# A second weight unit rounded behind the norm's square root instead of ahead of it

## The diff under test

The second unit of each next stage (`SECOND`) leaves the last step of the FFN and the output stage. ScalarE rounds it inside `norm`, behind the square root (and behind the load of the Silu table at norms 0, 2, 3 and 5); VectorE takes its remainder behind the last chunk of the norm. The two loops of the output stage are written out. At norm 0 the rounding moves from behind the norm into it.

```diff
 # ScalarE, ffn: pair
-                        if not last or u < 2 or f < 3:
+                        if not last or u < 2 or f < 3 and u == 2:
                             split(n + u + 2, ...)
 # ScalarE, norm
                 nc.scalar.activation(rowt[:, 1, :], rowt[:, 0, :], ACT.Sqrt).then_inc(std_ready, 1)
                 if k in NORM_OF:
                     nc.scalar.preload_act_table(ACT.Silu)
+                split(SECOND[k], 1)
                 if k == 4:
 # ScalarE, out_stage
-                with act.Fori(0, 2) as i:
-                    for u in range(2):
-                        squares(4 * stage + 2 * i + u, 2 * i + u)
-                        split(first + 2 * i + u + 2, u)
+                for q in range(4):
+                    squares(4 * stage + q, q)
+                    if q < 3:
+                        split(first + q + 2, q % 2)
 # ScalarE, start
             norm(0)
-            split(1, 1)
 # VectorE, norm
                     remainder(c)
                     if c + 2 < KD:
                         scaled(c + 2)
+                lower(SECOND[k], 1)
                 if k == 4:
 # VectorE, ffn: pair
-                        if not last or u < 2 or f < 3:
+                        if not last or u < 2 or f < 3 and u == 2:
                             lower(n + u + 2, ...)
 # VectorE, out_stage
-                with dve.Fori(0, 2) as i:
-                    ln = Links(i, 2, 2)
-                    for u in range(2):
-                        pair_update(third, 2 * i + u, 4 - 4 * u, first + 2 * i + u, ln)
-                        lower(first + 2 * i + u + 2, u)
-                    ln.end()
+                for q in range(4):
+                    pair_update(third, q, 4 - 4 * (q % 2), first + q, link)
+                    if q < 3:
+                        lower(first + q + 2, q % 2)
 # VectorE, start
             norm(0, True)
-            lower(1, 1)
 # constants
+SECOND = [1, IN0 + 1, FFN01 + 1, FFN10 + 1, IN1 + 1, FFN11 + 1]
```

## The program it belongs to

```python
def modulate(x, g, shift, scale):
    return rmsnorm(x, g) * (1 + scale) + shift

def ffn_half(x, g, shift, scale, gate, w1, w2):
    a, b = jnp.split(modulate(x, g, shift, scale) @ w1, 2, axis=-1)
    return x + 0.5 * gate * ((jax.nn.silu(a) * b) @ w2)
...
        xp = xp + mp[5] * op
        xs = xs + ms[5] * os_
```

## Baseline

| what | value |
|---|---|
| time, median of 3 runs | 1856.25 us |
| profiled execution: time, span | 1853.55 us, 1851.7 us |
| mean granted clock of TensorE | 0.915 |
| busy: PE, DVE, ACT | 1619.2, 852.8, 699.6 us |
| chain that ended last, by engine | PE 75%, DVE 11%, DMA 5%, ACT 4%, issue 3% |
| the same by line: L1618, L1620, L1619 of PE | 18%, 17%, 17% |
| the same: L2108 of PE | 1% |
| 1 MB loads of `raw` for the FFN, issue to landing | 5.1 us median of 88 |

### Profiler output for the unedited kernel

One profiled execution on the slowest core, in us unless ns is written; L12 is line 12 of the kernel. 1 busy time (PEld: TensorE's weight loads), 2 busy tenths in 40 slices (PEclk: granted clock), 3 DMA queues, 4 the chain that ended last, 5 costly groups with the idle time before them and its releaser, 6 DMA issues.

```text
span 1851.7 us, 31841 instructions
## 1 busy us (share of the span) xinstructions
PE 1619.2 (87%) x11834; PEld 1452.5 (78%) x11834; DVE 852.8 (46%) x1226; ACT 699.6 (38%) x856; POOL 150.4 (8%) x262
## 2 busy tenths in 40 slices
PE   4699999896799999699998898999884566699997
PEld 1499988795799998599998897888773344699996
DVE  0344433676444443444443432443375565444442
ACT  1433333332333333333332344665454443333332
POOL 6000000622020000000000001222100000000000
PEclk9899999898899999799999698999797666899998
DMA  9676688341366778567645443344404444234543
GB/s 256 210 241 225 198 261 259 100 152 44 114 196 205 228 231 267 182 211 228 212 143 182 125 148 92 98 116 164 181 1 127 128 140 127 91 113 159 161 152 98
DMA packets 278097, 304.05 MB, mean 164 GB/s; under 512 B 9929, under 2 KB 270129, under 8 KB 277896
## 3 DMA queue, kind: packets, MB, share of 16 engines
q1 hardware_dynamic: 273744, 287.55, 49.5%
q0 software_dynamic: 4288, 15.60, 2.5%
HBM read 299.92 MB, written 11.92 MB: 168 GB/s over the span
## 4 chain that ended last, share of the span: by engine, by line
PE 75%; DVE 11%; DMA 5%; ACT 4%; issue 3%; SPq 0%; DVEq 0%; POOL 0%; ACTq 0%; POOLq 0%
PE ps L1618 18%; PE ps L1620 17%; PE ps L1619 17%; PE ps L1843 7%; PE ps L1641 4%; DMA ada<-in_ada_w_dram 2%; DMA raw<-in_ffn_w_dram 2%; PE ps L2012 2%; PE ps L1827 2%; DVE wL L1066 2%; DVE smallS L1477 1%; ACT wH L702 1%; PE ps L1997 1%; PE ps L1940 1%; PE ps L2108 1%
## 5 line engine op out<-in xcount | busy, mean ns | idle before, releaser
L1618 PE MATMUL ps<-hH,wL 128*128 128x288 f32 x1824 | 557.9, 306 | 37.3 <-DVE hL L1123 22.2
L1066 DVE TENSOR_TENSOR wL<-raw,wH 128x2048 fp32r<-128x2048 f32 (+2 forms) x178 | 369.7, 2077 | 449.0 <-ACT wH L702 449.0
L702 ACT ACTIVATE wH<-raw 128x2048 fp32r<-128x2048 f32 (+2 forms) x178 | 309.9, 1741 | 642.3 <-PE ps L1620 535.1
L1619 PE MATMUL ps<-hL,wH 128*128 128x288 f32 x1824 | 545.9, 299 | 0.0
L1620 PE MATMUL ps<-hH,wH 128*128 128x288 f32 x1824 | 544.1, 298 | 0.0
L1618 PEld LDWEIGHTS ps<-hH,wL 128*128 128x128 f32 x1824 | 348.6, 191 | 60.1 <-issue 39.2
L1620 PEld LDWEIGHTS ps<-hH,wH 128*128 128x128 f32 x1824 | 350.8, 192 | 0.0
L1619 PEld LDWEIGHTS ps<-hL,wH 128*128 128x128 f32 x1824 | 350.5, 192 | 0.2
L1618 PE MATMUL ps<-hidH,wL 128*128 128x288 f32 x704 | 212.2, 301 | 6.3 <-DVE wL L1066 6.2
L1619 PE MATMUL ps<-hidL,wH 128*128 128x288 f32 x704 | 207.6, 295 | 0.0
L1620 PE MATMUL ps<-hidH,wH 128*128 128x288 f32 x704 | 207.4, 295 | 0.0
(11 more groups left out here) (352 smaller groups left out, 1684.8 us busy)
## 6 DMA issues: line engine op xcount, KB each, us to landing
raw<-in_ffn_w_dram SPq DMA_DIRECT2D x88, 1024.0 KB, 5.1
ada<-in_ada_w_dram SPq DMA_DIRECT2D x72, 1024.0 KB, 5.2
raw<-in_ffn_w_dram SPq DMA_DIRECT2D x32, 768.0 KB, 4.7
raw<-in_ffn_w_dram SPq DMA_DIRECT2D x32, 640.0 KB, 5.6
craw<-in_cache_cmp_kv_dram SPq DMA_DIRECT2D x64, 256.0 KB, 3.5
raw<-in_nsa_w_in_dram SPq DMA_DIRECT2D x10, 1024.0 KB, 5.3
raw<-in_even_w_in_dram SPq DMA_DIRECT2D x8, 1024.0 KB, 5.5
kr<-in_cache_sel_kv_dram SPq DMA_DIRECT2D x64, 128.0 KB, 2.2
```

The source lines that it names most:

```text
L702: nc.scalar.activation(wH[parity][:, 0:k * UW], raw[parity][:, 0:k * UW], ACT.Copy).then_inc(hi_done, 1)
L1066: nc.vector.tensor_tensor(wL[parity][:, 0:k * UW], raw[parity][:, 0:k * UW], wH[parity][:, 0:k * UW].bitcast(F32), ALU.subtract).then_inc( ...
L1618: nc.tensor.matmul(o, l_, rhsH, start=first, stop=False)
L1619: nc.tensor.matmul(o, h, rhsL, start=False, stop=False)
```

## Expected

TensorE waits at each norm for a serial chain whose mean stands behind VectorE's remainder. Gains of 2.6 us at norms 1 and 5, 2.4 at 2 and 3, 0.7 at 4, nothing at 0: 10.7 us, giving 1845.5; expected 1846, range 1841 to 1851.

## On the chip

The kernel now needs 0.62% less time.

The changed kernel takes 1844.52 us (median of 8 runs, 1840.41 to 1850.32), the kernel before 1856.25 us (8 runs, 1852.23 to 1861.48). The ratio is 0.9938 with a 95% interval of 0.992 to 0.9955, so 11.7 us less, between 8.4 and 14.8. The profiled execution took 1843.07 us, with a span of 1841.1 us against 1851.7 before.

What follows compares the result with a forecast made beforehand.

Steps and rivals of the forecast that it cites:

- 2.6 us at norms 1 and 5, 2.4 at norms 2 and 3: Gain at each of these norms from VectorE starting the mean some 0.1 us behind the sum of squares.
- 0.2 us set aside for a copy behind the rounding at norm 2: At norms 2 and 3 a 0.4 us copy follows ScalarE's moved rounding and costs perhaps 0.2 us.
- the other norms look alike: The last norm's pattern was taken to hold elsewhere, from ScalarE's 8.6 us wait for the mean over six norms.
- 0.7 us at norm 4: Gain before the odd stage: 2.6 us earlier less 1.9 us because the copy of peT stands behind the rounding.
- The moved work fits in behind: Rounding ends about with VectorE's 3.3 us of steps; the 2.29 us remainder fits within TensorE's remaining 3.2 us.
- The later load of the freed slot, the strongest way to slower: Second unit's slot frees 8.5 us later, delaying its 5.1 us load; four stages could cost 24 us; slower at 0.05.

## Review

### Why the prediction came out, and which of its terms were off

The main cause is shown: at five norms (norm 1 stands ahead of the even mixer, norm 4 ahead of the odd one, norms 2, 3 and 5 ahead of FFN halves) the mean of squares stood in VectorE's line behind a remainder of 2.29 us that nobody needed yet, which itself waited for 1.9 us of rounding on ScalarE. With both moved back, the first block of the next stage comes 2.7 us sooner behind the last squares at norms 2 and 5, and 9.7 us sooner over the five norms together. Doing that remainder twice in the old order cost 11.7 us in the rows and 13.3 us in time (10.2 to 16.3); writing out the loops without moving anything gave a ratio of 0.9999. At the last norm of the kernel before, the mean started at 1614.98 us, as the remainder ended, though the sum had been done since 1612.23. The Trainium skill, page "PSUM — Partial Sum Buffer", section "Engine vs sequencer instructions", says that the queues of ScalarE and VectorE are strictly first in, first out; by that rule the order of issue is the order of work, and the trace agrees.

The forecast was 1846 us, the measured time 1844.5 us: a gain of 11.7 us (8.4 to 14.8) where 10.7 had been summed up. That they lie so close is partly luck: norms 3 and 4 gave 0.75 and 0.84 us less than was put down for them, norms 1, 2 and 5 gave 0.1 to 0.3 us more, and the interval is too wide to test the single terms. Point by point:

- **2.6 us at norms 1 and 5, 2.4 at norms 2 and 3.** Norms 2 and 5 gave 2.69 and 2.70 us. The 0.2 us set aside for a copy behind the rounding at norm 2 was not lost. Norm 1 gave 2.81 us in the profile of the changed kernel and 1.90 in that of the same code with only norm 4 altered, so its size is not fixed; its sum of squares took 1.68 us in the first and 1.95 us in the second. Norm 3 gave only 1.65: this term was mis-sized. The step that failed is "the other norms look alike", read from one total of waits over six norms. Taken one by one the waits of norms 1 to 5 were in fact alike, 1.42 or 1.43 us each, but such a wait ended with the remainder and the mean behind it, and so could not show when the sum was done. At norms 3 and 4 the sum of squares ran at 1.2 GHz and took 2.29 us, not 1.24, so it ended 1 us later and left less of the remainder to save. What stood ahead of the low clock is in the rows too: at these two norms ScalarE had sat idle for 11 us until the first unit of the next stage landed, the last update of x stood behind that unit's remainder, and TensorE had just been idle, for 10.0 us at norm 4 and for 5.3 and 1.7 us at norm 3. Whether this idling alone set the clock was not tried.
- **0.7 us at norm 4.** The mechanism was right, but the size was off, and with it the sign: measured, the first block came 0.14 us later. The square root came 1.66 us earlier instead of 2.6 (the low clock again), and the copy of peT, which releases the run of small products that sets the start of the odd stage, moved back by 1.8 us against the square root. With the copy put ahead of the rounding, the first block came 1.79 us earlier than in the changed kernel. With only VectorE's remainder moved, norm 4 gained 1.42 us, so moving the rounding cost 1.6 us there.
- **The moved work fits in behind.** It does, but for the copy at norm 4. At the last norm of the changed kernel the rounding ended at 1608.93 us, 0.18 us ahead of the next work for ScalarE. The remainder ended at 1618.28 us, and behind none of the five norms does a wait of TensorE name it.
- **The later load of the freed slot, the strongest way to slower.** It cost nothing that the rows show: when the next unit of that slot was rounded behind the last norm, at 1626.46 us, ScalarE had been waiting for TensorE and not for the load, and so it had behind the other four.
- **The rounding's own part**, which the sum did not price apart. With only VectorE's remainder moved, each norm gained 1.3 to 1.4 us: then the square root waits for its table load, which stands behind the rounding. The other 1.3 us at norms 2 and 5, and 0.2 us at norm 3, come from moving the rounding too. The total times can't tell the two (0.9937 against 0.9938), so this split rests on the rows. Timed together, the kernel with the rounding moved as well and the copy of peT ahead of it took 1844.35 us and the one with only the remainder moved 1848.26 us. The Trainium skill, page "ScalarE: Activation LUTs", section "What ACT_TABLE_LOAD costs", gives 1283 ns for such a load and about as much again for a drain. The trace agrees with the first, 1.28 us; of the drain these rows show nothing, since the load starts 0.02 us behind the rounding and the square root 1.29 us behind the load's start, and the measurement decides.
- **The written-out loops**, left out of the sum, took 0.24 us off the way from the last update of x to the squares at norms 2 and 5, 0.5 us in all. How much of it reached the end is not shown: from the first to the last of the four squares of that stage it was 21.1 us before and after at norm 2, and 21.1 us instead of 20.9 at norm 5, and the loops' time alone (ratio 0.9999, 0.9986 to 1.0013) does not resolve it.

The norms account for 9.7 us and the loops for at most 0.5 us of the 10.6 us between the two spans. The rest is differences of both signs elsewhere, which no row here ties to the change. One is an attention stretch of the odd stage. Before:

```profile
1412.80:1415.80 3.00, 2.87 (x21) 0.99 (x21) 0.98 (x5) 1.73 (x4) 0.00 (x0) 1.00 0.76 215
```

And after, for the same score products:

```profile
1402.80:1408.20 5.40, 5.26 (x20) 1.26 (x20) 1.61 (x8) 1.73 (x4) 0.00 (x0) 0.52 0.69 197
```

The columns are the stretch, its us, the busy time of the five engines, the granted clock, the DMA share and GB/s. The products fell into a stretch at 1.2 GHz and took 2.4 us longer; with only the loops written out they were slow too, 4.4 us. Another is the start of the even stage: in the first 10 us from its first block TensorE did 52 matmuls at a granted clock of 0.68 in the profile of the changed kernel, and 31 at 0.50 in that of the kernel before. From that block to the last squares of the stage it was 145.9 us there and 150.0 to 150.7 us in the other five kernels. These two, 4.1 us less and 2.4 us more, and smaller ones elsewhere about cancel. The times of two of the other kernels were also further below the kernel before than their rows say: with only the remainder moved 11.7 us (8.4 to 15.1), where norms and loops together give 7.5 us, and with the copy of peT ahead of the rounding 16.4 us (12.5 to 20.3), where they give 11.1 us. What gave the rest is open.

### What to carry to other kernels

Work that is not yet needed should not be issued ahead of a link of a serial chain, even if the engine seems idle: first find what the next link waits for, then put the early work behind the last link that this engine still owes, and check that its own deadline holds. When several places look alike in a total of waits, read each one's own rows, above all the clock of the engine that the chain passes through and any small copy that would end up behind the moved work. And when the rows show a gain near the run-to-run spread, a run that pays the suspected cost once more tells more than another look at the total.

### What the runs showed of the hardware

While GpSimd builds the diagonal weights, VectorE's chunk steps at norm 1 are slower than at the other norms, and not always alike. In the changed kernel, with GpSimd's line below:

```profile
335.86 22.32 POOL L675 TENSOR_SCALAR diag<-const,vecC 128x128 f32<-128x128 f32 x28
...
347.05 0.51 DVE L1123 SCALAR_TENSOR_TENSOR hL<-tmp,adaT,hH 128x256 fp32r<-128x256 f32 x1
347.48 0.47 DVE L1116 SCALAR_TENSOR_TENSOR tmp<-xT,gs,rowt 128x256 f32<-128x256 f32 x1
```

In the kernel that differs from it at norm 4 alone:

```profile
348.11 0.66 DVE L1125 SCALAR_TENSOR_TENSOR hL<-tmp,adaT,hH 128x256 fp32r<-128x256 f32 x1
348.69 0.66 DVE L1118 SCALAR_TENSOR_TENSOR tmp<-xT,gs,rowt 128x256 f32<-128x256 f32 x1
```

The step takes 0.48 us at other norms. Here it takes 0.66 us, and the chunks' remainders (L1123) take 8.1 us from the start of the first to the end of the last, in the kernel before and in four other kernels run here. In the changed kernel's own profile nearly every step took 0.47 to 0.51 us and the remainders 6.2 us together, while GpSimd made 28 diagonals in 22.3 us where it had made 35 in 22.6 before. So it looks as if the two engines held each other up, and in one profile of six GpSimd paid more of it. The Trainium skill, page "SBUF — State Buffer", section "SBUF: two separate sides", says that the two engines share a port pair as an exclusive lock, which one holds for a whole instruction; the slower steps agree with sharing of that kind, though no run here separates the port from other causes. What decides who pays was not tried.
